# Order of the high and low matmul passes in one fused two-block transformer kernel

**Profile.** How to read it: one execution, slowest core, us unless ns; L and a number is a source line. 1 busy time by engine, 2 the same in 40 slices (tenths; PEclk the granted TensorE clock), 3 DMA queues, 4 the chain that set the end, 5 groups by cost and what they waited for, 6 DMA issues and landing times.

```text
span 2067.4 us, 28918 instructions
## 1 busy us (share of the span) xinstructions
PE 2001.4 (97%) x12306; PEld 1769.4 (86%) x12306; DVE 1320.6 (64%) x1312; ACT 917.4 (44%) x858; POOL 22.5 (1%) x45
## 2 busy tenths in 40 slices
PE   8999999998999999999999999989999999999998
PEld 7988888797888888887988888879998897988997
DVE  6665766798766867667656766664445456665444
ACT  5344333367334454334344343343435455644343
POOL 0000000000000000000000000000000000000000
PEclk9999999999999999999999999999999999999999
DMA  8444455545555425555434555525556453344442
GB/s 330 164 163 163 183 189 183 188 148 192 204 184 185 179 104 194 193 203 183 178 139 173 193 188 184 199 92 188 190 209 201 158 143 123 123 163 153 183 183 102
DMA packets 31989, 361.72 MB, mean 175 GB/s; under 512 B 3805, under 2 KB 4066, under 8 KB 9746
## 3 DMA queue, kind: packets, MB, share of 16 engines
q1 hardware_dynamic: 28146, 347.49, 45.5%
q0 software_dynamic: 3744, 12.77, 2.6%
HBM read 359.15 MB, written 1.10 MB: 174 GB/s over the span
## 4 chain that ended last, share of the span: by engine, by line
PE 80%; DVE 11%; ACT 6%; issue 1%; DMA 1%; SPq 0%; DVEq 0%; ACTq 0%
PE acc L913 27%; PE bank L1497 9%; PE bank L825 8%; PE bank L827 8%; PE bank L826 8%; PE bank L1499 4%; DVE w_lo L2446 2%; ACT w_hi L1862 2%; PE bank L864 1%; PE bank L866 1%; PE bank L865 1%; ACT w_hi L1873 1%; DVE w_lo L2451 1%; PE bank L1134 1%; DVE ht_both L2487 1%
## 5 line engine op out<-in xcount | busy, mean ns | idle before, releaser
L825 PE MATMUL bank<-ht_both,w_hi 128*128 128x256 f32 x1472 | 415.6, 282 | 8.6 <-DVE ffn_s L2972 4.3
L827 PE MATMUL bank<-ht_both,w_lo 128*128 128x256 f32 x1472 | 413.6, 281 | 0.0
L826 PE MATMUL bank<-ht_both,w_hi 128*128 128x256 f32 x1472 | 413.3, 281 | 0.0
L2451 DVE TENSOR_TENSOR w_lo<-raw,w_hi 128x4096 fp32r<-128x4096 f32 (+4 forms) x83 | 310.2, 3737 | 119.4 <-ACT w_hi L1873 119.4
L1862 ACT ACTIVATE w_hi<-raw 128x2048 fp32r<-128x2048 f32 x166 | 309.3, 1909 | 147.8 <-PE bank L827 139.4
L1873 ACT ACTIVATE w_hi<-raw 128x4096 fp32r<-128x4096 f32 (+4 forms) x91 | 283.5, 3115 | 178.8 <-PE bank L1499 156.7
L825 PEld LDWEIGHTS bank<-ht_both,w_hi 128*128 128x128 f32 x1472 | 279.0, 190 | 12.7 <-issue 6.0
L826 PEld LDWEIGHTS bank<-ht_both,w_hi 128*128 128x128 f32 x1472 | 279.3, 190 | 1.5 <-issue 0.5
L827 PEld LDWEIGHTS bank<-ht_both,w_lo 128*128 128x128 f32 x1472 | 279.2, 190 | 0.0
L2446 DVE TENSOR_TENSOR w_lo<-raw,w_hi 128x2048 fp32r<-128x2048 f32 x98 | 220.0, 2288 | 90.8 <-ACT w_hi L1862 90.8
L1497 PE MATMUL bank<-ht_both,w_hi 128*128 128x512 f32 x768 | 269.1, 393 | 0.0
(11 more groups left out here) (443 smaller groups left out, 3171.4 us busy)
## 6 DMA issues: line engine op xcount, KB each, us to landing
raw<-slabs_in SPq DMA_DIRECT2D x147, 2048.0 KB, 7.8
raw<-slabs_in SPq DMA_DIRECT2D x23, 1024.0 KB, 6.7
raw<-slabs_in SPq DMA_DIRECT2D x12, 512.0 KB, 11.2
g_tab<-gains_in POOLq DMA_DIRECT2D x11, 512.0 KB, 4.4
b_tab<-gains_in POOLq DMA_DIRECT2D x8, 512.0 KB, 5.2
raw<-slabs_in SPq DMA_DIRECT2D x2, 1152.0 KB, 5.5
raw<-slabs_in SPq DMA_DIRECT2D x1, 1280.0 KB, 5.9
a_bias<-bias_rows POOLq DMA_DIRECT2D x8, 128.5 KB, 3.5
```

Of the source, the lines that this page charges most:

```text
L825: nc.tensor.matmul(o, whi, xhi, start=first, stop=False)
L826: nc.tensor.matmul(o, whi, xlo, start=False, stop=False)
L827: return nc.tensor.matmul(o, wlo, xhi, start=False, stop=last)
L2451: nc.vector.tensor_tensor(w_lo[ring][:, 0:w], raw[ring][:, 0:w], w_hi[slot][:, 0:w].bitcast(F32), ALU.subtract).then_inc(lo_ready, 1)
```

**Timings so far.**

| | before |
| --- | --- |
| median of 3 runs | 2069.07 us (2067.64 to 2069.31) |
| the profiled execution: its time / its span | 2069.23 us / 2067.4 us |
| TensorE busy | 2001.4 us, 97% of the span |
| TensorE weight load busy (overlaps) | 1769.4 us, 86% |
| VectorE busy / ScalarE busy | 1320.6 us, 64% / 917.4 us, 44% |
| mean granted TensorE clock | 0.995 |
| DMA | 361.72 MB, mean 175 GB/s |
| chain that ended last | PE 80%, DVE 11%, ACT 6%, issue 1%, DMA 1% |

**Computes.**

```python
# first block, layer i: mixers are retention (i = 0, 3), LRU (1), MLA (2)
h = layer_norm(ALPHA * h + mix, ln_g[i, 0], ln_b[i, 0])
h = layer_norm(ALPHA * h + sq_relu_mlp(h, mlp_w1[i], mlp_w2[i]), ln_g[i, 1], ln_b[i, 1])
# second block
x = x + 0.5 * swiglu(rmsnorm(x, ffn1_norm[l]), ffn1_w1[l], ffn1_w3[l], ffn1_w2[l])
h = rmsnorm(x, mix_norm[l])
x = x + hybrid_mixer(h, ...)          # dilated attention (A) and axial GQA (B), gated
x = x + 0.5 * swiglu(rmsnorm(x, ffn2_norm[l]), ffn2_w1[l], ffn2_w3[l], ffn2_w2[l])
return rmsnorm(x, final_norm)

def swiglu(x, w1, w3, w2):
    return (jax.nn.silu(x @ w1) * (x @ w3)) @ w2
```

**Modification.**

1. Retention layer 3: the first query slab runs all its matmuls on `w_hi` for two banks, then those on `w_lo` (`pairs_low_last`). The hybrid's first slab of `aq` does so too.
2. MLP, first down product of each of the four layers: all passes on `w_hi` for both tiles, then those on `w_lo`.
3. Both SwiGLU stages, second hidden block: passes on `w_hi` for both banks, then those on `w_lo` (`second_hidden`). VectorE makes that slab's `w_lo` after the first block's gated product and not before it; a one-element Silu ahead of the first Silu is added on ScalarE.
4. `down_end` with `b_low`: in the last down product of both retentions and both SwiGLU stages, tile 0's first half takes the matmuls on high activations first.
5. At the norms ahead of both SwiGLU stages and of the hybrid, ScalarE copies half a slab to `w_hi`, then the transposed tile 0 to `ht_hi`, then the other half. The matmuls ahead of the norm's second tile wait for halves. The count of `keep_clock` ahead of the first SwiGLU stage is 4 in place of 6.
6. Hybrid: the first tile of values is multiplied ahead of the first scores, and the waits for the values' copies move to where they are used.

The parts cut are the order of bank tickets, the same half waits in `first_gated_tile`, and the later waits for `a_v`.

```diff
...
@@ -867,12 +867,13 @@
                                          stop=k == kn - 1)
                 m.then_inc(bank_full[ticket[key][0]], 1)
 
-            def tokens_high(key, g, t, width, kn, kstep):
+            def tokens_high(key, g, t, width, kn, kstep, by_halves=0):
 
                 o, c = psum(*key)[:, 0:width], slice(t * P, (t + 1) * P)
                 wait_free(*key)
-                pe.wait_ge(hi_ready, g + 1)
                 for k in range(kn):
+                    if k % 4 == 0:
+                        pe.wait_ge(*((piped_half, by_halves) if by_halves and k == 0 else (hi_ready, g + 1)))
                     need_ht(k, [t])
                     a = k * kstep
                     nc.tensor.matmul(o, ht_hi[:, k, c], w_hi[g % 2][:, a:a + width], start=k == 0, stop=False)
@@ -886,6 +887,27 @@
                     m = nc.tensor.matmul(psum(*key)[:, :], ht_hi[:, k, c], w_lo[g % RING][:, a:a + 512],
                                          start=False, stop=k == KD - 1)
                 if half == 1:
+                    m.then_inc(bank_full[ticket[key][0]], 1)
+
+            def pairs_low_last(keys, g):
+
+                pe.wait_ge(hi_ready, g + 1)
+                for i, key in enumerate(keys):
+                    wait_free(*key)
+                    for j in range(2):
+                        for k in range(KD):
+                            need_ht(k)
+                            a = k * 512 + i * 256 + j * P
+                            for x in (ht_hi, ht_lo):
+                                nc.tensor.matmul(psum(*key)[:, j * S:(j + 1) * S], w_hi[g % 2][:, a:a + P], x[:, k, :],
+                                                 start=j == 0 and k == 0 and x is ht_hi, stop=False)
+                need(g)
+                for i, key in enumerate(keys):
+                    for j in range(2):
+                        for k in range(KD):
+                            a = k * 512 + i * 256 + j * P
+                            m = nc.tensor.matmul(psum(*key)[:, j * S:(j + 1) * S], w_lo[g % RING][:, a:a + P],
+                                                 ht_hi[:, k, :], start=False, stop=j == 1 and k == KD - 1)
                     m.then_inc(bank_full[ticket[key][0]], 1)
 
             def mixer_ahead(layer):
@@ -947,7 +969,8 @@
                     m = part(t, g, xhi, xlo, i0, range(kn), first)
                 m.then_inc(done, 1)
 
-            def down_end(n, first, done, a, b, a_ahead=0, b_ahead=None, ahead=None, low_last=False):
+            def down_end(n, first, done, a, b, a_ahead=0, b_ahead=None, ahead=None, low_last=False,
+                         b_low=None):
 
 
 
@@ -974,10 +997,23 @@
                     if a_ahead == kna:
                         m.then_inc(done, 1)
                 b_ready()
-                part(0, gb, bhi, blo, ib, range(knb), last=True, halves=(0,)).then_inc(acc_half, 1)
+                if b_low is None:
+                    part(0, gb, bhi, blo, ib, range(knb), last=True, halves=(0,)).then_inc(acc_half, 1)
+                else:
+                    for k in range(knb):
+                        for w_part in (w_hi[gb % 2], w_lo[gb % RING]):
+                            nc.tensor.matmul(acc[0][0][:, :], bhi[:, k, 0:P], w_part[:, k * D:k * D + 512],
+                                             start=False, stop=False)
+                    b_low(0)
+                    for k in range(knb):
+                        m = nc.tensor.matmul(acc[0][0][:, :], blo[:, k, 0:P], w_hi[gb % 2][:, k * D:k * D + 512],
+                                             start=False, stop=k == knb - 1)
+                    m.then_inc(acc_half, 1)
                 part(0, gb, bhi, blo, ib, range(knb), last=True, halves=(1,)).then_inc(acc_full, 1)
                 if a_ahead < kna:
                     part(1, ga, ahi, alo, ia, range(a_ahead, kna), first and a_ahead == 0).then_inc(done, 1)
+                if b_low is not None:
+                    b_low(1)
                 part(1, gb, bhi, blo, ib, range(knb), last=True, halves=(0,)).then_inc(acc_half, 1)
                 n = N_LN if n == N_LN - 1 else n
                 if n not in TR_AFTER:
@@ -993,7 +1029,7 @@
                 if ahead is not None:
                     ahead()
                     if n == N_LN:
-                        keep_clock(("tr", TR_AFTER[n], 1, 0), 6)
+                        keep_clock(("tr", TR_AFTER[n], 1, 0), 4)
                     transposes(n, 1, keep=False)
                     return
                 keep_clock(("tr", TR_AFTER[n], 1, 0), 3)
@@ -1149,6 +1185,10 @@
                     slab(f"o{hd}")
                     pe.wait_ge(ry_lo_ready, 8 * j + 2 * hd + 2)
 
+                def last_ready():
+                    slab("o3")
+                    pe.wait_ge(ry_hi_ready, 8 * j + 6 + 1)
+
                 def back(hd):
                     return (ret_slab(layer, f"o{hd}"), 4, ry_hi[hd % 2], ry_lo[hd % 2])
 
@@ -1158,6 +1198,9 @@
                 else:
                     mixer_first(layer)
                 for s in range(4):
+                    if layer > 0 and s == 0:
+                        pairs_low_last([("qk", layer, i) for i in range(2)], ret_slab(layer, "q0"))
+                        continue
                     g = slab("qk"[s // 2] + str(s % 2))
                     for i in range(2):
                         up_pair(("qk", layer, 2 * s + i), g, (i * 256, i * 256 + P), KD, 512, ht_hi, ht_lo)
@@ -1185,7 +1228,8 @@
                 gate(3)
                 rows_transposed(3)
                 down_end(2 * layer, False, slab_used, (*back(2), 0, lambda: rows_ready(2)),
-                         (*back(3), 0, lambda: rows_ready(3)), a_ahead=3, b_ahead=3,
+                         (*back(3), 0, last_ready), a_ahead=3, b_ahead=3,
+                         b_low=lambda t: pe.wait_ge(ry_lo_ready, 8 * j + 6 + t + 1),
                          ahead=lambda: first_hidden_tile(layer, 0))
 
             def lru(layer):
@@ -1525,8 +1569,15 @@
                 first_hidden_tile(layer, 1)
                 first_hidden_low(layer)
                 second_hidden()
-                ready(0, g0 + 2)
-                down(g0 + 2, 4, mlp_hi[0], mlp_lo[0], True, down_done, 2 * layer + 1)
+                pe.wait_ge(hi_ready, g0 + 3)
+                pe.wait_ge(mid_lo, MLP_B * layer + 1)
+                for t in range(TT):
+                    acc_free(2 * layer + 1, t)
+                    high_part(t, g0 + 2, mlp_hi[0], mlp_lo[0], range(4), True)
+                need(g0 + 2)
+                for t in range(TT):
+                    m = low_part(t, g0 + 2, mlp_hi[0], range(4))
+                m.then_inc(down_done, 1)
 
                 def block(b, r=0):
                     hidden(b + 1, g0 + 2 * b + 1, r)
...
@@ -1595,6 +1646,26 @@
                                        k == 0, k == KD - 1)
                         m.then_inc(bank_full[i], 1)
 
+                def second_hidden():
+
+                    pe.wait_ge(hi_ready, g0 + 2)
+                    for i, n in ((0, n0), (1, n1)):
+                        pe.wait_ge(bank_read[i], n + 1)
+                        for j in range(2):
+                            for k in range(KD):
+                                a = i * (SLAB // 2) + k * 256 + j * P
+                                for x in (ht_hi, ht_lo):
+                                    nc.tensor.matmul(bank[i][:, j * S:(j + 1) * S], w_hi[1 - par][:, a:a + P], x[:, k, :],
+                                                     start=j == 0 and k == 0 and x is ht_hi, stop=False)
+                    for i in range(2):
+                        pe.wait_ge(*((lo_half, FFN_B * f + 2) if i == 0 else (lo_ready, g0 + 2)))
+                        for j in range(2):
+                            for k in range(KD):
+                                a = i * (SLAB // 2) + k * 256 + j * P
+                                m = nc.tensor.matmul(bank[i][:, j * S:(j + 1) * S], w_lo[(g0 + 1) % RING][:, a:a + P],
+                                                     ht_hi[:, k, :], start=False, stop=j == 1 and k == KD - 1)
+                        m.then_inc(bank_full[i], 1)
+
                 def ready(b, g, r=0):
                     pe.wait_ge(lo_ready, r * 4 + (g + 1))
                     pe.wait_ge(ffn_lo_done, r * 2 + (b + FFN_B * f + 1))
@@ -1603,7 +1674,7 @@
                 n = N_LN + 1 + 2 * f
                 first_gated_tile(f, 1)
                 first_gated_low(f)
-                hidden(1, g0 + 1)
+                second_hidden()
                 ready(0, g0 + 2)
                 down(g0 + 2, 2, ffn_hi[0], ffn_lo[0], True, ffn_down, n)
 
@@ -1611,6 +1682,11 @@
                     hidden(b + 1, g0 + 2 * b + 1, r)
                     ready(b, g0 + 2 * b + 2, r)
                     down(g0 + 2 * b + 2, 2, ffn_hi[0], ffn_lo[0], False, ffn_down)
+
+                def last_ready():
+
+                    need(g0 + 2 * last + 1)
+                    pe.wait_ge(ffn_hi_done, FFN_B * (f + 1))
 
```

(55 more changed lines are left out.)

**After the run.** The edit saved 1.2% of the run time.

| | before | after | after, run again beside the later experiments |
| --- | --- | --- | --- |
| median | 2068.36 us (2067.23 to 2069.31, 4 runs) | 2042.58 us (2042.28 to 2042.81, 4 runs) | 2047.49 us (2043.15 to 2049.44, 4 runs; before beside it 2067.97) |
| ratio to before, 95% interval | | 0.9881 [0.9868, 0.9893] | 0.9896 [0.9878, 0.9914] |
| the profiled execution: time / span | 2069.23 / 2067.4 us | 2042.28 / 2040.5 us | 2048.51 / 2046.7 us |
| TensorE busy / idle in the span | 2001.4 / 66.0 us | 1995.2 / 45.3 us | 1999.2 / 47.5 us |
| mean granted TensorE clock | 0.995 | 0.999 | 0.997 |

The account below looks back on a forecast made before the run. TensorE, busy for 97% of the span, was taken as the bound. Terms 14.8 + 3.5 + 1.7 + 0.7 - 1.3 made 19.4 us; three quarters, 14.6 us, gave 2054.5 us, between 2048.0 and 2062.5.

Parts of the forecast that it names:

- gaps of this kind partly come back at the next wait, so I take three quarters: Whole kernel: closed gaps partly reopen as weight copies follow the matmuls two slabs behind; 19.4 us was cut to 14.6.
- The gaps' own terms: TensorE waits at borders of stages: 14.8 us taken off the chain, before the clock and the norms.
- The second hidden blocks: SwiGLU stages: the wait for the first gated block's reduction goes, as VectorE reduces before making the low slab; 4.3 us.
- the MLP down products: First MLP down product: the wait for a low slab goes because the high slab is ready by then; 3.3 us.
- The first scores: Hybrid attention: TensorE's wait at the first scores goes; 1.3 us.
- the first query slabs: First query and `aq` banks: the waits for a low slab ahead of them go; 3.9 us.
- The last down products: Last downs: perhaps 1.2 us of the 1.9 us wait for `ffn_lo`, and about 0.8 more at the retentions.
- The norms: Three norms: fillers and half copies gain 1.7 us at the first SwiGLU stage, 0.7 at the hybrid, lose 1.3 at the last.
- Tile 1 still waits for its own norm, so most becomes idle time: Three norms: tile 0 moves up 1.85 us, but most of that becomes idle time ahead of tile 1.
- The loss ahead of the last stage: Norm ahead of the last SwiGLU stage: the late half copy pushes tile 1's squares back by about 1.3 us.
- The clock: Matmuls run slower after a gap, about 1.7 us lost behind one of 2.2 us; closing such gaps wins 3.5 us in all.
- The way to the other side: Idle time at three norms lowers the clock some 20 us each, the first head's softmax is waited for; 2070 us.

**Why the prediction was too cautious.**

The forecast was 2054.5 us, 14.6 us faster, with a range of 2048.0 to 2062.5; the kernel took 2042.58 us, and 2047.49 us when it was run again. The direction was right, and so was the place of the gain; the size was too small. Of the 11.2 us that were missing in the first measurement, 4.8 are a discount that the prediction took off its own sum, about 4 are terms of that sum that were too small, and the rest is the clock and chance.

- **The main cause** of the measured gain is that TensorE waits less at the borders of stages, and that all of it reaches the end: its idle time fell from 66.0 to 45.3 us of a span that fell by 26.9 us, and in a second pair of profiles from 65.6 to 47.5 us, 18.1 us of 19.6. Two fillers left out are 1.7 us more in both. Of the first pair's 20.7 us, 2.2 are waits that the change does not touch.
- **The step that failed** is "gaps of this kind partly come back at the next wait, so I take three quarters". The full sum was 19.4 us, which would have given 2049.7 us, inside the range. None of the closed gaps came back: with the second hidden blocks of the SwiGLU stages alone put back as before, each stage took 2.4 us more for a gap of 2.16 us; with the first MLP down products put back, 1.0 to 1.3 us more for gaps of 0.8 to 0.9; with the hybrid's first query slab put back, 1.8 us more for a gap of 1.7. With only the order changed on the kernel before, so that the low weight passes run last, the kernel was 12.5 us faster by the medians for 11.5 us of gaps (8.5 to 15.3 by the interval), and no new wait for a low slab appeared. The likely reason is that TensorE is busy for 98% of the span and the other engines have slack behind a border. The changed kernel's new waits, 0.6 us at the hybrid's values and 1.1 us for the normed tile, belong to the values' new place and to the half copies.
- **The gaps' own terms**, with the norms, were 15.9 us without the clock and came to about 20. The second hidden blocks gave 4.8 for 4.3 and the MLP down products about 4.2 for 3.3, since a stage lost about 0.2 us more than the idle time of its gap; no row names why. The first scores gave 1.6 us of idle time for 1.3: their move also took away a wait of 0.9 us for the copies of the values, which the sum left out, and brought one of 0.6 us at the values. With the first query slabs put back in the old order those 0.6 us were still there. The last down products gave 2.5 us of idle time for 2.0, and the first query slabs their full 3.9.
- **The norms** (two fillers fewer ahead of the first SwiGLU stage, and half a weight copy moved behind the transposed tile at three norms) were forecast at 1.7 + 0.7 - 1.3 = 1.1 us and gave 2.8. Tile 0 was to move up by 1.85 us at all three; against the old order of the copies it moved up by 1.17, 1.45 and 0 us. "Tile 1 still waits for its own norm, so most becomes idle time" was wrong ahead of the first SwiGLU stage: with the copies alone put back, tile 1 started 1.1 us later there, since VectorE's norm of tile 1 had stood behind tile 0's low part. The hybrid gave 0.66 us, as forecast. The loss ahead of the last stage is real but 0.70 us and not 1.3: ScalarE ended tile 1's norm 1.25 us later, but TensorE was still busy with tile 0's matmuls for 0.6 us of that. With the whole copy it did not wait ahead of tile 1's transposes, and with the halves it waited 0.50 us.
- **The clock** was counted at 3.5 us for the gaps that close. In the first pair of profiles the matmuls took 4.5 us less beyond the fillers, with stretches at half the clock falling from five to one ahead of the end; in the second pair it was nothing (three in each). Behind the three large gaps of 2.16 to 2.27 us a half-clock stretch came in 6 of 9 cases over four profiles that had them, at 1.5 us each; three gaps at that rate make 3.1 us, an estimate from few profiles. Filling these gaps in the kernel before took the stretches away there but brought 1.6 us only, 0 to 3.9 by its interval, and its profile showed a longer one elsewhere. So the term is of the right size as an average, and no experiment shows that closing the gaps brings it. The Trainium skill (TensorE: Matmul & The Clock Gate, What's actually happening) says of the slow matmuls at a kernel's start that their number differs from run to run. In the middle of this kernel the traces show the like, with one and three stretches in two profiles of the changed kernel.
- **The way to the other side** (the clock falls at the three norms for some 20 us each, and the first head's softmax is waited for) did not come. TensorE's wait for that softmax has no row after. Half-clock stretches did fall at norms in some profiles, of 3.4 us and with about 1.3 us lost, but also with the old order of the copies. The 0.91 over 19 us from which the prediction read 20 us is the mean over one such stretch of 3.4 us.
- **The two measurements** of the changed kernel, 2042.58 and 2047.49 us, differ at places where no gap closed. Their profiles are 6.2 us apart: 2.6 us lie in two stages with a half-clock stretch at a norm, 2.2 us in the hybrid (1.2 us more idle time, and a slower pace of the same matmuls for the rest), and 1.3 us in the first retention.

What stays open: what the half-clock stretches take from the two kernels on average, and so how much of the time between 20.5 and 25.8 us is the change's.

**What to carry to other kernels.**

Where the engine that bounds the kernel waits at the border of a stage for one operand of several, run first all the work that needs only what is ready, and let the late operand be made under it; on an engine that is busy for 97% such a gap was worth its full length and about 0.2 us more here, so don't discount it unless a row names the wait that would take its place. Reduce and free the banks before starting a long piece of work that is needed later. Loading the activation table while its engine is idle belonged to the same change, and what it is worth by itself was not measured. Moving a copy behind a hand-over helps only where the hand-over waited for the copy: of three norms two gained (1.1 and 0.66 us) and one lost 0.70, so that each place is to be judged by its own row.

**What the runs showed of the hardware.**

- The same sequence of 128 x 256 matmuls ran at two paces under a granted clock of 1.00: 179 of them in 20 us in one profile of the kernel before and 172 in the other, at the same place in the hybrid stage (113.3 and 117.8 ns from start to start). Over the hybrid stage this comes to 2.3 us between these two profiles and to 1.0 us between the two of the changed kernel, and no row names its cause.

```profile
1580.00:1600.00 20.00, 20.00 (x179) 20.00 (x178) 7.70 (x4) 10.19 (x8) 0.00 (x0) 1.00 0.43 154
```

```profile
1580.00:1600.00 20.00, 20.00 (x172) 20.00 (x172) 6.72 (x4) 9.98 (x7) 0.00 (x0) 1.00 0.39 146
```

- A stretch at half the clock cost nothing where TensorE waits for others anyway: in the attention part of the changed kernel's first profile it turned 1.5 us of the wait for `a_pt` into busy time. The hybrid stage took 307.85 us with it (1.4 us of such waits), and 308.02 us without any stretch (2.9 us of such waits) in the profile with the first MLP down products put back, whose work in this stage is the same.
- The times of the changed kernel agreed within 0.5 us on one occasion (2042.28 to 2042.81) and spread over 6.3 us on another (2043.15 to 2049.44), while its own stages without a half-clock stretch agreed within about 0.2 us between the two profiles, but for the first retention and the hybrid.
